# Output projections after the head phases: two passes over all output tiles instead of one

**Profile.** The page is one execution under the profiler, slowest core; times in us unless marked ns, Lnnn a source line. Parts: engine busy times, 40 slices in busy tenths (PEclk is TensorE's granted clock), DMA queues, the critical chain, the costliest instruction groups (busy, mean ns, idle before and its releaser), DMA issues.

```text
span 3610.7 us, 59062 instructions
## 1 busy us (share of the span) xinstructions
PE 3465.4 (96%) x19584; PEld 2984.7 (83%) x19584; DVE 2291.8 (63%) x3508; ACT 1711.8 (47%) x2446; POOL 393.7 (11%) x442
## 2 busy tenths in 40 slices
PE   8999999988999998999999989999999989999999
PEld 7888888867787877888888878878888878888878
DVE  6666666655665655666666657765666656666665
ACT  5444444444443554444444446754444435444443
POOL 1000000011122201000000011210333421101010
PEclk9999999999999999999999999999999999999999
DMA  6565555543443543666555554555444435444435
GB/s 225 186 186 186 186 186 186 165 143 123 137 154 116 191 153 123 186 186 186 186 186 186 182 163 162 188 161 181 152 147 149 146 117 175 145 151 140 147 126 169
DMA packets 167920, 592.35 MB, mean 164 GB/s; under 512 B 18320, under 2 KB 22672, under 8 KB 167712
## 3 DMA queue, kind: packets, MB, share of 16 engines
q1 hardware_dynamic: 166688, 587.11, 51.6%
q10 hardware_dynamic: 1152, 4.19, 0.3%
HBM read 589.14 MB, written 2.10 MB: 164 GB/s over the span
## 4 chain that ended last, share of the span: by engine, by line
PE 47%; issue 13%; DVE 4%; ACT 2%; POOL 2%; ACTq 0%; DVEq 0%; POOLq 0%
PE bank L383 26%; PE bank L384 13%; PE bank L574 2%; PE bank L381 2%; DVE w_low L1210 1%; ACT w_high L808 1%; PE bank L380 1%; PE bank L588 1%; POOL work L1790 1%; DVE normed L1255 1%; POOL rstd L1742 1%; DVE residual L1245 0%; PE bank L466 0%; DVE increment L1242 0%; PE bank L473 0%
## 5 line engine op out<-in xcount | busy, mean ns | idle before, releaser
L383 PE MATMUL bank<-normed,w_high 128*128 128x512 f32 x5820 | 2124.2, 406 | 15.1 <-DVE w_low L1210 9.9
L1210 DVE TENSOR_TENSOR w_low<-w_raw,w_high 128x1024 fp32r<-128x1024 f32 (+1 forms) x1120 | 1366.5, 1230 | 678.8 <-ACT w_high L808 656.6
L384 PE MATMUL bank<-normed,w_low 128*128 128x256 f32 x5820 | 1641.2, 282 | 0.0
L808 ACT ACTIVATE w_high<-w_raw 128x1024 fp32r<-128x1024 f32 (+1 forms) x1120 | 1161.3, 1043 | 695.1 <-PE bank L384 669.7
L383 PEld LDWEIGHTS bank<-normed,w_high 128*128 128x128 f32 x5820 | 1104.7, 190 | 272.3 <-issue 17.8
L384 PEld LDWEIGHTS bank<-normed,w_low 128*128 128x128 f32 x5820 | 1110.0, 191 | 21.0 <-issue 7.7
L383 PE MATMUL bank<-mixed,w_high 128*128 128x512 f32 x2268 | 815.1, 401 | 31.9 <-DVE increment L1242 19.1
L384 PE MATMUL bank<-mixed,w_low 128*128 128x256 f32 x2268 | 638.6, 282 | 0.0
L383 PEld LDWEIGHTS bank<-mixed,w_high 128*128 128x128 f32 x2268 | 428.9, 189 | 137.7 <-DVE increment L1242 24.0
L825 ACT ACTIVATE parts<-bank 128x256 f32<-128x256 f32 x456 | 174.0, 382 | 760.0 <-PE bank L381 759.4
L384 PEld LDWEIGHTS bank<-mixed,w_low 128*128 128x128 f32 x2268 | 431.0, 190 | 7.7 <-issue 0.5
(11 more groups left out here) (242 smaller groups left out, 2408.7 us busy)
## 6 DMA issues: line engine op xcount, KB each, us to landing
w_raw<-w_hg SPq DMA_DIRECT2D x128, 512.0 KB, 3.5
w_raw<-w_att SPq DMA_DIRECT2D x128, 512.0 KB, 3.5
w_raw<-w_up1a SPq DMA_DIRECT2D x64, 512.0 KB, 4.2
w_raw<-w_up1b SPq DMA_DIRECT2D x64, 512.0 KB, 4.1
w_raw<-w_up2a SPq DMA_DIRECT2D x64, 512.0 KB, 4.1
w_raw<-w_up2b SPq DMA_DIRECT2D x64, 512.0 KB, 4.2
w_raw<-w_rg SPq DMA_DIRECT2D x64, 512.0 KB, 3.6
w_raw<-w_up1c SPq DMA_DIRECT2D x48, 512.0 KB, 3.8
```

Source lines behind the costliest of these rows:

```text
L383: nc.tensor.matmul(banks[b][:, :], hi, x, start=starts and k == 0, stop=False)
L384: last = nc.tensor.matmul(banks[b][:, 0:S], lo, x[:, 0:S], start=False, stop=False)
L808: A_(wh[slot][:, 0:width], raw[slot][:, 0:width], ACT.Copy).then_inc(wh_done, 1)
L1210: TT(wl[slot][:, 0:width], raw[slot][:, 0:width], wh[slot][:, 0:width].bitcast(F32), ALU.subtract).then_inc(wl_done, 1)
```

**Timings so far.**

- median of 3 runs: 3620.53 us (3617.46 to 3620.82)
- profiled execution, its own time: 3612.52 us
- span of its profile: 3610.7 us
- TensorE (PE) busy: 3465.4 us, 96%
- weight loads (PEld): 2984.7 us, 83%
- VectorE (DVE): 2291.8 us, 63%
- ScalarE (ACT): 1711.8 us, 47%
- GpSimd (POOL): 393.7 us, 11%
- read from memory: 589.14 MB, 164 GB/s over the span

**Task.**

```python
# block 1: 8 attention heads and 4 gated linear attention (GLA) heads, then
x = x + jnp.concatenate([o_attn, o_gla], axis=-1) @ w_out
# then cross attention to 256 memory rows, which needs rms_norm(x) and rms_norm(mem); then a feed-forward
# block 2, first layer: RG-LRU (8 heads of 256) and HGRN2 (16 heads of 128)
y = jnp.concatenate([y_a, y_b], axis=-1) @ rec_w_out[j]      # the kernel adds y_a's and y_b's parts apart
x = x + y
# block 2, second layer: differential attention (8 heads), after rms_norm(x)
x = x + (o.reshape(bsz, s, ATT_WIDTH) * jax.nn.silu(g)) @ att_w_out[j]
```

**Change tried.** A projection becomes two phases of 16 units, one unit to an output tile: the first pass takes the first 8 input tiles of all 16 output tiles, the second the last 8. Each unit opens and closes its accumulation, is drained, and is added to x, so that every output tile is drained and added twice. The weights' units are the same, loaded in another order. The first pass holds the last heads' remaining steps, one slot to a unit; the second waits for the last heads. In a second pass that prepares the next norm, the high part and the squares of an output tile are made one unit behind its addition and the low part two units behind. The loads of the memory rows stand behind the first four units of `wout2`, and their norm beside its 16 units.

```diff
+        def passes(name):
+            return [(f"{name}{half}", KD, KD) for half in (1, 2)]
...
-                                    ("wout", 2 * KD, KD), ("memk", 8, 4), ("xq", 8, 4), ("memv", 8, 0), ("xo", 8, 0),
+                                    *passes("wout"), ("memk", 8, 4), ("xq", 8, 4), ("memv", 8, 0), ("xo", 8, 0),
...
@@ loads
+                    def load_half(i):
                         for s in range(RING):
-                            load(i + q0, s, src[i * RING + s], width)
-                    load_mem()
-                    first = 2
+                            load(i + q0, s, src[i * 2 * RING + (4 * (s // 2) + 2 * halves[name][1] + s % 2)], width)
+
+                    if name == "wout2":
+                        load_half(0)
+                        load_mem()
+                        first = 1
+                    with sp.Fori(first, units // RING) as i:
+                        load_half(i)
+                    continue
@@ TensorE, end of heads_phase
                 if then:
-                    steps, c = left(table, n, per), 2 * UT
-                    for j in range(len(steps)):
-                        for step, h in steps[j]:
+                    q0, g0, units, _ = place[then]
+                    steps = left(table, n, per)
+                    for j in range(units):
+                        for step, h in steps.get(j, []):
                             run(step, h)
-                        early(then, c * j // len(steps), c * (j + 1) // len(steps), STARTS[then][0])
+                        if j == 0:
+                            pe.wait_ge(*STARTS[then])
+                        unit(q0 + j // RING, j % RING, [(j % 2, 0, UT, True, True, g0 + j)], Y)
...
+            def second_pass(name):
+                def body(i, qq, grp):
+                    for j in range(RING):
+                        if isinstance(i, int) and i == 0 and j == 0:
+                            pe.wait_ge(*STARTS[name])
+                        if name == "wout2" and i == 3 and j == 3:
                             sum_chunks("memk")
+                        unit(qq, j, [(j % 2, UT, UT, True, True, grp + j)], Y)
+                bodies(name, RING, body, peel=KD // RING if name == "wout2" else 1)
@@ ScalarE
+            def added_tile(name, n, at_):
+                act.wait_ge(x_done, n + (added(name) - KD + 1))
+                if name in PREPARES:
+                    high(PREPARES[name], n, x_tile(n))
+                square_tile(SQUARES[name], n, at_, 2, x_tile(n))
+
+            def first_pass(name, steps, run):
+                q0, g0, units, _ = place[name]
+                for j in range(units):
+                    ahead(name, q0, j, units, True)
+                    for step, h in steps.get(j, []):
+                        run(step, h)
+                    part_out(q0, j, g0 + j, j % 2)
+
+            def second_pass(name):
+                def body(i, qq, grp, last):
+                    for j in range(RING):
+                        ahead(name, qq, j, RING, last)
+                        part_out(qq, j, grp + j, j % 2)
+                        if name in SQUARES and not (isinstance(i, int) and i + j == 0):
+                            added_tile(name, i * RING + (j - 1), (j + 1) % 2)
+                        if name == "wout2":
+                            with_mem(i, j)
...
@@ VectorE
+            def first_pass(name, steps, run):
+                q0, g0, units, _ = place[name]
+                for j in range(units):
+                    ahead(name, q0, j, units, True)
+                    for step, h in steps.get(j, []):
+                        run(step, h)
+                    add_to_x(name, g0 + j, j % 2, j, 1.0)
+
+            def second_pass(name):
+                to = PREPARES.get(name)
+                def body(i, qq, grp, last):
+                    for j in range(RING):
+                        ahead(name, qq, j, RING, last)
+                        if to and not (isinstance(i, int) and i == 0 and j < 2):
+                            low(to, i * RING + (j - 2), x_tile(i * RING + (j - 2)))
+                        add_to_x(name, grp + j, j % 2, i * RING + j, 1.0)
+                        if name == "wout2" and RING * i + j >= 2:
+                            low_mem(RING * i + j - 2)
...
@@ GpSimd, wout_squares
-                    if 2 <= i < 6:
-                        add_chunk("memk", i - 2)
+                    if i in (1, 3, 4, 5):
+                        add_chunk("memk", (1, 3, 4, 5).index(i))
```

More of the change, by code:

```diff
@@ L207, in ffn_phases @@
             return [x for c, n in zip("abc", PARTS) for x in ((f"up{f}{c}", 4 * n, 2 * n), (f"dn{f}{c}", 2 * KD, KD))]
+        def passes(name):
+            return [(f"{name}{half}", KD, KD) for half in (1, 2)]
         for name, units, groups in [*ffn_phases(1),
                                     ("mixa", 6 * HEADS_A, 3 * HEADS_A), ("gla", 12 * HEADS_G, 6 * HEADS_G),
-                                    ("wout", 2 * KD, KD), ("memk", 8, 4), ("xq", 8, 4), ("memv", 8, 0), ("xo", 8, 0),
+                                    *passes("wout"), ("memk", 8, 4), ("xq", 8, 4), ("memv", 8, 0), ("xo", 8, 0),
                                     *ffn_phases(2),
-                                    ("rg", 8 * HEADS_R, 4 * HEADS_R), ("rouA", 2 * KD, KD),
-                                    ("hg", 8 * HEADS_H, 4 * HEADS_H), ("rouB", 2 * KD, KD),
-                                    ("att", 16 * HEADS_D, 8 * HEADS_D), ("aout", 2 * KD, KD)]:
+                                    ("rg", 8 * HEADS_R, 4 * HEADS_R), *passes("rouA"),
+                                    ("hg", 8 * HEADS_H, 4 * HEADS_H), *passes("rouB"),
+                                    ("att", 16 * HEADS_D, 8 * HEADS_D), *passes("aout")]:
             place[name] = (q, g, units, groups)
@@ L219, in block_kernel @@
         down = [n for n in names if n.startswith("dn")]
-        adds = [n for n in names if n in down + ["wout", "xo", "rouA", "rouB", "aout"]]
+        halves = {f"{n}{half}": (n, half - 1) for n in ("wout", "rouA", "rouB", "aout") for half in (1, 2)}
+        adds = [n for n in names if n in down or n in halves or n == "xo"]
         def added(name):
@@ L243, in block_kernel @@
         PREPARES = {names[names.index(n) - 1]: n for n in ("mixa", "up2a", "rg", "att")}
-        SQUARES = PREPARES | {"wout": "xq"}
+        SQUARES = PREPARES | {"wout2": "xq"}
         takes, at = {}, 0
@@ L285, in schedule @@
                 run(step, h)
[L287 to L291, removed]
         block = ctx.enter_context(nc.Block())
@@ L320, in _ @@
                 q0, _, units, _ = place[name]
-                src = w[WEIGHTS.get(name, name)]
+                src = w[halves[name][0] if name in halves else WEIGHTS.get(name, name)]
                 width = tiles(name) * P
@@ L346, in _ @@
                     first = 1
-                if name == "wout":
-                    for i in range(2):
+                if name in halves:
+                    def load_half(i):
                         for s in range(RING):
-                            load(i + q0, s, src[i * RING + s], width)
-                    load_mem()
-                    first = 2
+                            load(i + q0, s, src[i * 2 * RING + (4 * (s // 2) + 2 * halves[name][1] + s % 2)], width)
[6 more added lines that the diff above has]
+                    continue
                 with sp.Fori(first, units // RING) as i:
@@ L590, in recur @@
                     last.then_inc(lru["gated"], 1)
[L592 to L607, removed]
             def heads_phase(name, nb, table, run, heads=1, opening={}, opener=None, then=None):
@@ L649, in project @@
                 bodies(name, RING, body, peel=3 if name == "up1a" else 1)
-            def units_of(name):
-                return place[name][2]
             def add_phase(name, ready):
@@ L660, in body @@
                     for j in range(RING):
[L661 to L665, removed]
+                        if isinstance(i, int) and i == 0 and j % 2 == 0:
                             pe.wait_ge(*ready[j // 2])
-                        if name == "wout" and i == 7 and j == 0:
+                        unit(qq, j, [(j % 2, half * (j // 2), half, j < 2, j >= 2, grp + j % 2)], Y)
+                bodies(name, RING, body)
+            def second_pass(name):
[4 more added lines that the diff above has]
+                        if name == "wout2" and i == 3 and j == 3:
                             sum_chunks("memk")
-                        unit(qq, j, [(j % 2, half * (j // 2), half, j < 2, j >= 2, grp + j % 2)], Y)
-                bodies(name, RING, body, peel=units_of(name) // RING if name == "wout" else 1)
+                        unit(qq, j, [(j % 2, UT, UT, True, True, grp + j)], Y)
+                bodies(name, RING, body, peel=KD // RING if name == "wout2" else 1)
             def cross():
@@ L755, in _ @@
             tails = {"rouB": HEADS_G, "aout": HEADS_G + HEADS_H // 2}
```

(73 more changed lines are left out.)

**Estimate beforehand.** The prediction took TensorE to bound the kernel. Of 51 us lost at four head-phase ends it took back about 46 (42 at three, 4 at attention), less 6 for stalls: 40 us, giving 3581 us, from 3566 to 3602.

**Outcome.** Change in run time: -1.6%.

The changed kernel takes 3562.19 us (four runs, 3561.11 to 3564.56) against 3619.06 us before (3617.46 to 3620.82): a ratio of 0.9844, 95% interval 0.9827 to 0.9861, or 57 us less. Its profiled execution took 3562.9 us. In 25 later runs the kernel before took 3609.34 to 3621.86 us, 3616.68 in the median; against that the gain is 54.5 us.

A forecast was written before the change was run, and what follows sets the result against it.

The forecast's parts named there:

- The stretches around these ends lose: Four head-phase ends: TensorE loses 8.0, 8.5, 12.4 and 5.9 us, with the lowered clock 51 us together; about 46 come back.
- falls to a mean of 0.86, 0.83, 0.97 and 0.96: Granted clock around the four head-phase ends: its fall costs 8.4, 5.1, 1.5 and 1.6 us more.
- HGRN2's end loses 12.4 us: End of the HGRN2 head phase: 12.4 us of TensorE time lost, 1.5 us more by clock, nearly all taken back.
- I charge 6 us for stalls: Second passes with a normed tile's low part, and memory-row loads: VectorE, 2.5 of 2.80 us a unit, costs 6 us.
- The strongest way to slower: All 128 units: VectorE, waiting in order, falls behind 0.7 us each, 90 us against 46, giving 3664 us; slower had chance 0.03.
- a net 40: Gain forecast on the path: 46 us taken back at the four ends less 6 us for stalls.

**Why the time fell, and why the forecast was too high.**

The main cause: the last heads' steps pass from engine to engine, and TensorE had too little independent work between them. With a whole weight unit (2.82 us) behind each step the four projections take 386.4 us and not 433.8; with the same two passes, but only two units among the steps and their drains behind the last step, they take 444.6, and the kernel 3623.2 us, a little over the kernel before; with half a unit behind each step they take 405.2, and the kernel 3581.9. Nothing else in the change is needed to explain the 47 us. Another 6 to 10 us of gain, by which runs are set against each other, lie elsewhere (below).

The forecast, 3581 us with a range of 3566 to 3602, was faster, as it came out, but the measured 3562.2 lies below the range. Point by point:

- *"The stretches around these ends lose" 51 us, and about 46 of them come back.* The size held: the first 16 units with the steps became 45.9 us shorter. The split over the ends did not hold: 15.5, 8.3, 16.0 and 6.1 us were measured for GLA, RG-LRU, HGRN2 and attention, where about 16, 14, 14 and 4 were forecast. That the sum came out is luck in part: RG-LRU missed by 5, and HGRN2 and attention made up 4 of it.
- *The granted clock "falls to a mean of 0.86, 0.83, 0.97 and 0.96", which is 8.4, 5.1, 1.5 and 1.6 us more.* This counted the low clock over waits as well. At the RG-LRU end TensorE resumed at 2394.8 us and its pairs were back at 0.35 us by 2400.1. In these 5.3 us it did eight pairs, 2.8 us of work at 2.4 GHz, so the low clock cost 2.5 us and not 5.1; the rest of the dip, from 2389.9 us on, fell into a wait that was there anyway. These 2.6 us, and 2.1 us in which TensorE after the change waits for a bank to be drained, are most of why this end gave back 8 us and not 14. With idle matmuls in the old holes the clock stayed at 2.4 GHz, and the RG-LRU projection fell by 2.3 us.

  The Trainium skill, in "TensorE: Matmul & The Clock Gate", section "HAM oscillation — how this bites in real kernels", puts the extra time at the throttled time times one half. The trace here differs where part of the throttled time is a wait: 10.2 us at 1.2 GHz (twice the 30 us times 0.17 that the stretch lost in its mean) should by that rule cost 5.1 us, and the work within them lost 2.5.
- *HGRN2's end loses 12.4 us by TensorE's busy row, and 1.5 us by the clock.* It gave back 16.0. A row of busy time hides part of the loss: before, 2.98 us passed from the start of one step's matmuls to the next (2929.22 to 2932.20). A step is 0.80 us of that (after the change the next pair starts 0.80 us behind it) and its one pair 0.35, so 1.83 us were lost, and the trace counts 1.50 of them as idle.

  The Trainium skill says in "Perfetto Trace Analysis", section "Identifying the Most-Contended Engine", that matmul busy time is a poor measure of how close a kernel is to roofline and that the busy time of the weight loads is a better one. That agrees here: over the first 16 units of this projection, 69.8 us before and 53.8 after, the time without a matmul fell by 12.3 us (12.6 to 0.3) and the time without a weight load by 14.8 (22.0 to 7.2), which is nearer to the 16.0.
- *"I charge 6 us for stalls" in the second passes of `wout` and `rouB`, which prepare the memory rows and the next norm.* This is the step that failed most. VectorE was indeed nearly full, 55.5 of 60 us about the second pass of `wout` (1190:1250), but TensorE lacked only 1.8 us in the same 60, and the last 16 units of the two projections took 48.3 and 45.3 us against 48.7 and 46.5 before: 1.7 us less, not 6 more. None of TensorE's waits in those 60 us is for a weight unit; that this is owed to the lead of three units, with which VectorE splits the weights, is argued and not shown. The stall that did come lies where none was charged, in the 2.1 us at the RG-LRU end.
- *The strongest way to slower, VectorE 0.7 us behind in each of 128 units.* It did not happen: after the change the last 16 units of the RG-LRU projection take 45.1 us, 2.82 us a unit, as before, with twice the drains.
- *The base.* The sum was taken from 3620.5 us, the median of three runs; over 25 later runs the kernel before stands at 3616.7 (and over seven more at 3619.05). By the 25 that is 3.9 us of the miss. The projections are 7.4 us of it (47.4 against a net 40), nearly all from the stall term. The remaining 7 us (54.5 less 47.4) lie in phases whose instructions the change does not touch.

Those 7 us go with the clock in the other phases, for which the forecast had no term. The phases outside the projections took 3162.3 and 3167.6 us in two profiles of the kernel before, with 72 and 82 us at 1.2 GHz, and 3159.4 and 3161.2 in two of the changed kernel, with 65 and 68. The first feed-forward part took 189.7 us in both profiles before, with 3.4 us at 1.2 GHz (a mean of 0.91 in 20:40), and 188.1 and 188.2 after, with none; differential attention took 461.1 us in both before, with 27.3 us, and 458.9 and 457.6 after, with 23.9 and 20.5. Why the clock falls less often there is open: the instructions of these phases are the same, and with the two passes but no fill there were 72 us again, and 3162.1 us in all.

**What to carry to other kernels.**

Where a serial chain of small steps must end before a large product can be finished, split the product so that a part which doesn't need the chain can be spread between its steps, at least as much per step as the step waits; half a unit behind each step kept 60% of the 47 us here. The extra drains (64 of them) cost little: over the whole kernel TensorE's waits for this kind of drain (`increment`) went from 19.1 to 21.3 us. Price a lowered clock only over the time in which the engine works, and a nearly full helper engine only where the main engine's own waits show it late. Keeping an engine busy with idle work kept its clock up here, but gave back 2.3 us at one end of three and nothing at the two where that work stood between the steps of the chain.

**What the hardware showed that was not expected.**

The same holes cost very different amounts of clock. At the HGRN2 end the kernel before had a mean granted clock of 0.97 over 50 us; with two passes, but the same steps and only two units among them, it was 0.74, though no wait there was over 2.1 us, and a step's eight matmuls took 2.04 us and not 1.13. The projection there had 30.7 us at 1.2 GHz and took 122.7 us; before it had 3.4, and took 116.3. In order of time, from that run:

```profile
2933.07 1.13 PE L580 MATMUL bank<-work 128*128 128x128 f32 x8 [1.97 <-POOL work L1885]
...
2936.05 2.04 PE L580 MATMUL bank<-work 128*128 128x128 f32 x8 [1.50 <-POOL work L1885]
...
2939.84 2.04 PE L580 MATMUL bank<-work 128*128 128x128 f32 x8 [1.10 <-POOL work L1885]
```

The waits hardly differ from those of the kernel before; in the one the clock fell to 1.2 GHz for most of them, in the other it stayed at 2.4 but for 3.4 us. So a stretch with waits of 1 to 2 us at every step may run at either level, and the gain of filling it has a part that can't be read from one profile.
